# Value products three tiles behind their scores, with six buffers for the probabilities

### What does this kernel compute?

```python
x = x + 0.5 * swiglu(rms_norm(x, g1), w_gate1, w_up1, w_down1)
proj = rms_norm(x, g) @ w_in
# per query block, for each of 2 groups of 4 heads (head dimension 64)
p_c = softmax(q @ kc.T * SCALE + bias);  o_c = p_c @ vc      # compressed keys
imp = p_c @ overlap;  idx = top_k(imp, 16)                   # which blocks of 64 keys
p_s = softmax(q @ ks[idx].T * SCALE + bias);  o_s = p_s @ vs # selected keys
p_w = softmax(q @ kw.T * SCALE + bias);  o_w = p_w @ vw      # the last 512 keys
o = gate0 * o_c + gate1 * o_s + gate2 * o_w
x = x + concat(y_a, o) @ w_out
x = x + 0.5 * swiglu(rms_norm(x, g2), w_gate2, w_up2, w_down2);  x = rms_norm(x, gf)
```

### What does the change do?

The list `lag` holds three tiles rather than two before the oldest is weighed, and the probabilities have six buffers rather than four.

```diff
@@ attention_groups, tile()
         G.append((0.6, [("sc", t)]))
         if waiting:
             G[-1][1].append(waiting.pop(0))
-        if len(lag) == 2:
+        if len(lag) == 3:
             weigh(lag.pop(0))
         G[-1][1].append(("ex", t))
         lag.append(t)
@@
-    PT = [sb("PT%d" % i, [128, 512], BF16) for i in range(4)]
+    PT = [sb("PT%d" % i, [128, 512], BF16) for i in range(6)]
@@ pv()
-                mm = pe.matmul(bank[:, wid * h:wid * h + wid], lhsT=PT[t % 4][:, 128 * h:128 * h + 128],
+                mm = pe.matmul(bank[:, wid * h:wid * h + wid], lhsT=PT[t % 6][:, 128 * h:128 * h + 128],
@@ ex()
-            act.activation(out=PT[t % 4][:, :], in_=psb[bank_of["sc", t]][:, :], func=AF.Exp, scale=0.125).then_inc(*S["ex"].up(t))
+            act.activation(out=PT[t % 6][:, :], in_=psb[bank_of["sc", t]][:, :], func=AF.Exp, scale=0.125).then_inc(*S["ex"].up(t))
```

### Where does the old version spend its time?

How to read it: one execution, slowest core, us unless ns; L and a number is a source line. 1 busy time by engine, 2 the same in 40 slices (tenths; PEclk the granted TensorE clock), 3 DMA queues, 4 the chain that set the end, 5 groups by cost and what they waited for, 6 DMA issues and landing times.

```text
span 3210.5 us, 59215 instructions; the slowest of 8 cores (3187.8 to 3210.5 us)
## 1 busy us (share of the span) xinstructions
PE 2971.8 (93%) x19322; PEld 1435.4 (45%) x19322; DVE 1417.5 (44%) x3036; ACT 1583.8 (49%) x2829; POOL 232.1 (7%) x440
## 2 busy tenths in 40 slices
PE   6979889999779999999899998999999999899997
PEld 2334334444334444445444554445544455355533
DVE  4345353555225544453535425354254442533153
ACT  2243242445214554366524775257752677578731
POOL 2221213011110100000000100001000000000000
PEclk9999999999889999999999999999999999999999
DMA  9989999547795443534354423634245332422254
GB/s 180 168 163 216 218 166 166 124 146 183 155 211 143 143 133 117 163 106 120 107 167 133 132 83 115 187 95 132 81 139 167 87 100 77 131 65 70 75 148 126
DMA packets 236434, 436.39 MB, mean 136 GB/s; under 512 B 29515, under 2 KB 52043, under 8 KB 234860
## 3 DMA queue, kind: packets, MB, share of 16 engines
q1 hardware_dynamic: 176172, 317.33, 33.4%
q0 software_dynamic: 56256, 112.05, 20.0%
q10 hardware_dynamic: 3712, 3.21, 0.4%
HBM read 454.81 MB, written 62.44 MB: 161 GB/s over the span
## 4 chain that ended last, share of the span: by engine, by line
PE 74%; DMA 10%; DVE 5%; ACT 5%; issue 4%; POOL 0%; SPq 0%; DVEq 0%; ACTq 0%; POOLq 0%
PE psb L743 17%; PE psb L720 16%; PE psb L730 16%; PE psb L869 9%; PE psb L895 5%; PE psb L871 4%; PE psb L757 3%; DMA W<-wu 3%; PE psb L921 2%; DMA W<-wd 2%; DMA W<-scr_w 1%; DMA scr_wu<-W 1%; PE psb L773 1%; DMA W<-wfm 1%; DMA W<-scr_wfm 1%
## 5 line engine op out<-in xcount | busy, mean ns | idle before, releaser
L1073 ACT ACTIVATE PT<-psb 128x512 bf16<-128x512 f32 x1452 | 835.0, 598 | 474.6 <-PE psb L871 238.5
L720 PE MATMUL psb<-hF,W 128*128 128x512 bf16 x2816 | 765.5, 383 | 15.8 <-DVE hF L1160 6.1
L730 PE MATMUL psb<-hF,W 128*128 128x512 bf16 x2816 | 757.1, 382 | 14.2 <-DVE actT L1182 7.8
L743 PE MATMUL psb<-actT,W 128*128 128x512 bf16 x2816 | 716.6, 383 | 11.6 <-DMA W<-wd 11.1
L1166 DVE SCALAR_TENSOR_TENSOR th<-th,psb 128x512 f32<-128x512 f32 x352 | 241.4, 686 | 584.5 <-ACT th L982 584.1
L982 ACT ACTIVATE th<-psb 128x512 f32<-128x512 f32 x352 | 210.2, 597 | 583.0 <-PE psb L720 574.5
L869 PE MATMUL psb<-QS,KS 128*128 128x512 bf16 x1056 | 398.9, 380 | 10.5 <-ACT PT L1073 10.5
L720 PEld LDWEIGHTS psb<-hF,W 128*128 128x128 bf16 x2816 | 257.0, 98 | 281.2 <-issue 47.3
L895 PEld LDWEIGHTS psb<-Vs,PT 128*128 128x128 bf16 x4224 | 265.2, 98 | 258.7 <-issue 30.0
L730 PEld LDWEIGHTS psb<-hF,W 128*128 128x128 bf16 x2816 | 257.5, 98 | 271.2 <-issue 35.2
L743 PEld LDWEIGHTS psb<-actT,W 128*128 128x128 bf16 x2816 | 254.6, 98 | 262.0 <-issue 31.5
(11 more groups left out here) (160 smaller groups left out, 2482.2 us busy)
## 6 DMA issues: line engine op xcount, KB each, us to landing
W<-scr_wg SPq DMA_DIRECT2D x264, 256.0 KB, 2.8
W<-scr_wu SPq DMA_DIRECT2D x264, 256.0 KB, 2.9
W<-scr_wd SPq DMA_DIRECT2D x192, 256.0 KB, 2.7
W<-wg POOLq DMA_DIRECT2D x88, 256.0 KB, 11.6
W<-wu POOLq DMA_DIRECT2D x88, 256.0 KB, 11.6
W<-scr_wd SPq DMA_DIRECT2D x96, 192.0 KB, 2.4
W<-scr_wfm SPq DMA_DIRECT2D x72, 256.0 KB, 4.3
W<-wd POOLq DMA_DIRECT2D x64, 256.0 KB, 12.2
```

The costliest lines, as they stand in the source:

```text
L720: mm = pe.matmul(psb[bank_of["gate", n, f]][:, :], lhsT=wt[:, k, :], rhs=hF[:, k, :], start=k == 0, stop=k == 7)
L730: mm = pe.matmul(psb[bank_of["up", n, f]][:, :], lhsT=wt[:, k, :], rhs=hF[:, k, :], start=k == 0, stop=k == 7)
L743: mm = pe.matmul(psb[bank_of["dn", n, d]][:, :], lhsT=wt[:, f - 8 * s, :], rhs=actT[:, f, :], start=f == 0, stop=f == NF - 1)
L1073: act.activation(out=PT[t % 4][:, :], in_=psb[bank_of["sc", t]][:, :], func=AF.Exp, scale=0.125).then_inc(*S["ex"].up(t))
```

### How fast was the old version?

| | before |
|---|---|
| median of 3 runs | 3206.26 us (3204.88 to 3208.29) |
| the profiled execution, its own time | 3212.06 us |
| span of its slowest core | 3210.5 us |
| spans of the 8 cores | 3187.8 to 3210.5 us |
| TensorE busy | 2971.8 us (93%) |
| ScalarE busy | 1583.8 us (49%) |
| VectorE busy | 1417.5 us (44%) |
| chain that ended last | TensorE 74%, DMA 10%, VectorE 5%, ScalarE 5%, issue 4% |

### Faster or slower?

The edit saved 0.74% of the run time.

The changed kernel took 3179.8 to 3185.3 us, the kernel before 3204.9 to 3208.3 us. The ratio is 0.9926 (95% interval 0.9903 to 0.9948), so the change took off about 24 us. A repeat on another chip gave a median of 3178.0 us in 4 runs and a ratio of 0.9924 (0.9898 to 0.9950). In some runs of every kernel one die or both ran at a lower granted clock and took up to 16% longer (3520 us and more for the changed one), and every time and ratio here is of the other runs.

What follows compares the result with a forecast made beforehand. The prediction took TensorE to set the time where attention is interleaved with feed-forward matmuls, with only its idle time able to change. 3206.3 us, less 4, plus about 2, gave 3204 us, range 3196 to 3210.

Steps and rivals of the forecast that it cites:

- the time taken off: Where attention is interleaved with feed-forward matmuls: TensorE idle time removed, entered in the sum as 4 us less.
- The engine that bounds the kernel, and that only its idle time can be won: Attention interleaved with feed-forward matmuls: TensorE sets the time; with no instruction added or removed, only its idle time changes.
- The size of the waits for PT, 7.5 us, of which 3 to 5 would go: Value products (L895) waited 7.5 us for exponentials, 19 times; 3 to 5 us of it would really go.
- That the scores' wait would stay, since tile t always waits for tile t-3, and that ScalarE's exponentials keep their order: Score matmuls (L869), three banks: their 11.2 us of waits, 8 times, would stay; exponentials keep order and 598 ns each.
- That stopped value products would only become stopped scores, so that little is won each time: A late ScalarE would stop the following score instead; each time only one value product and perhaps two feed-forward matmuls won.
- New waits in block 0, 1 to 3 us: First block, mask transpose (L903) and output transpose (L909): two or three new waits, 1 to 3 us together.
- The way to a slower kernel, through later VectorE chains: Every block: later chains hold banks 5 to 7 and transposes longer, about 3214 us; chance 0.11 slower by over 0.2%.

### Why was the prediction wrong?

The forecast was no change worth measuring (3204 us, 3196 to 3210); the kernel took about 24 us less than before, 3180 to 3185 us. The term that failed is the time taken off, put at 4 us: the attention stretches of blocks 1 to 7 alone lost 22 us.

**The main cause.** TensorE waited less for exponentials that ScalarE took late, at the value products and at the scores. What a matmul's start comes later than its usual distance from the one before is called lost here; in the attention stretches of blocks 1 to 7 the change saved 18.5 us of it: 10.0 at the value products that waited for exponentials, 5.9 at the feed-forward matmuls, 2.3 at the scores, 1.2 at value products that waited for a bank held by VectorE, less 0.9 elsewhere. Two things are behind the first and the third figure.

The first is slack. A value product of the kernel before came only 1.4 us (block 7) or 1.8 us (blocks 5 and 6) behind the end of its scores, in the median, and its exponential takes 0.6 us. 26 times in blocks 1 to 7 the exponential was later than that, held in ScalarE's queue behind a tanh that waited for its gate matmuls, behind a table load of 1.28 us, or behind other work. A third tile makes the distance 2.1 and 2.6 us, and all 26 waits are gone. 22 of them (7.2 us) lay away from the norm that is worked during attention, and there nothing came in their place: scores lost 1.4 us rather than 1.3. Halving the exponential, or putting it directly behind its scores, left 6.2 and 6.8 us of value product waits at two tiles and none at three, so it is the slack against any lateness that counts, not one reason for it. Two more buffers with two tiles as before left the stretches of blocks 1 to 4 as they were to 0.1 us.

The second is ScalarE's order beside that norm. There a score waited 1.2 to 2.2 us, once in each of blocks 1 to 6, for an exponential that stood behind the norm's table load (1.28 us) and root: 11.5 us together. In the changed kernel that exponential stands ahead of them. Value products and scores together lost 14.3 us within 12 us behind the norm's sum before, and 9.3 after. That this is order and not slack is shown by the kernel with two tiles whose exponentials stand directly behind their scores: its scores lost 2.6 us rather than 12.9, its value products and scores within 12 us behind the norm's sum 8.1 rather than 14.3, and its stretches were 9 to 11 us shorter. With exponentials so placed in both kernels the third tile took off 12 to 14 us of stretches and not 22. The plan's order was nobody's aim here: that three tiles put the exponential on the good side is luck, and four tiles put it back on the bad one.

**The engine that bounds the kernel, and that only its idle time can be won: right.** The matmuls and their shown length of 0.38 us stayed; the attention stretches shrank by 22 us.

**The size of the waits for PT, 7.5 us, of which 3 to 5 would go: undersized.** They were 10.0 us, and all went, 7.2 us of them with nothing in their place. The row counts a wait from the modelled end of the matmul before, 0.38 us behind its start, while without a wait the next one starts 0.22 us behind it. At 2855.10 us the profile shows 0.27 us idle where the start came 0.44 us late. Of 10.0 us in 26 waits the row so shows 7.5 in 19. TensorE's busy time fell by 9 us in these stretches with the same work, some 4 of it by shorter spells at 1.2 GHz, so the rest was waiting that had counted as busy. The Trainium skill has this in "Perfetto Trace Analysis", section "Tensor Engine Instruction (MATMUL, LD_WEIGHTS)": the end of a matmul in the profile is a model and not an observation; the trace agrees, as starts follow each other in 0.22 us under a shown length of 0.38.

**That the scores' wait would stay, since tile t always waits for tile t-3, and that ScalarE's exponentials keep their order: the step that failed.** The three score banks also serve the transposes and the norm's sum. In the kernel before, all eleven score waits in blocks 1 to 7 (12.9 us) ended 0.14 us behind the exponential of tile t-2, not of t-3, and six of them, 11.5 us, were those behind the norm's table load and root. The exponentials kept their order among themselves but not against the root, and the old waits shrank to 3.9 us: 9.0 us won that the sum put at nothing.

**That stopped value products would only become stopped scores, so that little is won each time: wrong at most places.** With three tiles, 13 score waits of 6.7 us do end 0.14 us behind the exponential of t-3, as foreseen, but 6.3 of the 6.7 lie within 12 us behind the norm's sum. At the 22 value products away from it, which had waited 7.2 us, only some 0.4 us of such waits came: most of these exponentials were late by less than the time that the third tile gives. A fourth tile did not bring more of these: they came to 4.1 us. What made that kernel slower than the one with three (a ratio to the kernel before of 0.9961 against 0.9924) is in the attention stretches again the order: six waits behind the norm's root came back with 10.4 us, and the scores lost 16.3 us. The stretches explain 6 to 9 us of its loss; the rest lies outside them, where the cores of one run differ by 10 us and more.

**Feed-forward matmuls waiting for VectorE: missing from the sum.** They lost 17.0 us in starts before (14.5 of it ended by VectorE) and 11.1 after, most of the difference in blocks 1 to 3. In each pair of kernels that differ in the third tile alone they lose less with it (17.4 and 10.7 with half exponentials, 23.6 and 14.7 with early ones). What brings this, earlier tanhs or the places of the matmuls, was not isolated and stays open.

**New waits in block 0, 1 to 3 us: right in size.** There the mask transpose lost 7.8 us of starts rather than 6.4, the output transposes no more than before.

**The way to a slower kernel, through later VectorE chains: did not happen.** The 13.7 us of waits of the output transposes were set in the first block, but most of them lie later: in blocks 1 to 7 they lost 12.7 us before and after, and the value products that wait for VectorE lost less, 4.0 rather than 5.2.

On the queue: the exponentials stood behind a tanh for which ScalarE idled 0.66 us, although their scores were done. The Trainium skill says in the same section of "Perfetto Trace Analysis" that ScalarE takes its instructions strictly in order; the trace agrees, as the exponentials stayed behind. A table load took 1.28 us, and the next function began at once, 1.29 us behind the load's start. The Trainium skill has, in "ScalarE: Activation LUTs", section "What ACT_TABLE_LOAD costs", 1283 ns for the load and about 1380 ns more for a drain; the load agrees, and the drain doesn't show here, so the measured 1.3 us decides.

### What carries over to other kernels?

Where a bounding engine hands work to an in-order engine that serves two streams, set the distance by the late cases (a stalled instruction ahead, a table load) and not by the mean. Then look where the second stream's long steps stand in that engine's queue: one exponential ahead of a norm's root rather than behind it was worth up to 2.2 us in each block, and at two tiles that move alone took 9 to 11 us off the stretches. Size waits of pipelined matmuls from starts, not from idle rows. Change the distance one step at a time and compare the queues' order after each: where two streams are merged by weights, every step also moves one against the other, and the fourth tile took back 6 of the 18 us in this way.

### What did the runs show of the hardware?

- Waiting hides in TensorE's busy time: a 512-column matmul was shown as 0.38 us while the next could start 0.216 us behind it, and a start that came 0.44 us late was listed as 0.27 us idle.
- After a table load of 1.28 us the next ACTIVATE began 11 to 13 ns later, in all 97 loads of core 7 of the kernel before.
- An exponential of 256 columns from PSUM took 384 ns and one of 512 columns 598 ns: half the columns saved 36%.
- A value product of four matmuls of 65 columns started 0.14 us behind the end of the exponential it waited for, in each of the 26 waits of the kernel before.
